# Last output tile, final norm and stores by token halves; another bank order ahead of the neighbourhood scores

## What was changed

The last tile of `w_down_2` (the eighth) is computed as two halves of 256 tokens, one after the other, in banks 1 and 2. Each half has its own scaling, addition, square, sum over features (banks 6 and 7), reciprocal root and output scaling; the sum of half 0 stands after the seventh of 16 steps of half 1. VectorE scales four tiles of half 0, then takes the last tile of half 1, then the rest. The stores become eight of half the tokens. In the neighbourhood block the values' two groups of six banks become 2 to 7 and 0 to 5, instead of 0 to 5 and 6, 7, 0 to 3.

```diff
@@ -163,7 +163,7 @@
     for ct in range(8, 16):
         S("na_w_qkv", (0,), 0, 8, plain(128 * ct), next(turn))
     for cg in range(2):
-        moving("na_w_qkv", (0,), D, 2048 + 512 * cg, 512, ((0, 1, 2, 3, 4, 5), (6, 7, 0, 1, 2, 3))[cg])
+        moving("na_w_qkv", (0,), D, 2048 + 512 * cg, 512, ((2, 3, 4, 5, 6, 7), (0, 1, 2, 3, 4, 5))[cg])
     turn = turns(6, 1)
     for ct in range(8):
         S("na_w_out", (0,), 0, 8, plain(128 * ct), next(turn))
@@ -568,6 +568,11 @@
         return RS2 if l else BRS0
+    LAST_BANKS, HALF_N = (1, 2), 256
+
+    def token_half(ap, n):
+        return ap[:, HALF_N * n:HALF_N * n + HALF_N]
+
     def halved(ap):
         return ap.rearrange("p (a k) -> p a k", a=2)
@@ -1108,6 +1113,35 @@
         conv_ffn(1, [SEGL], tables(), iter(()))
+
+        def final_sums(n):
+
+            p = bank(6 + n, ("ln", "fin2", n))
+            q.wait_ge(("sqacc", "mlp1", 6))
+            e.matmul(p[:, 0:HALF_N], ONES, token_half(SQ[0], n), start=True, stop=False, skip_group_check=True)
+            q.wait_ge(("sqh", n))
+            e.matmul(p[:, 0:HALF_N], ONES, token_half(SQ[1], n), start=False, stop=True, skip_group_check=True
+                     ).then_inc(q.did("sqhmm", n))
+
+        def last_down():
+
+            js = [chunk("w_down_2") for _ in range(2)]
+            for n in range(2):
+                p = bank(LAST_BANKS[n], ("evh", n))
+                for pi, i in enumerate(js):
+                    q.wait_ge(("hi", i), ("lo", i))
+                    for k in range(8):
+                        kk = 8 * pi + k
+                        q.wait_ge(("ul", 1, 1, kk))
+                        for ti, (w, xs) in enumerate(((WHI, U.hi), (WHI, U.lo), (WLO, U.hi))):
+                            m = e.matmul(p[:, 0:HALF_N], tiles(w, i)[:, k, :], token_half(xs[:, kk, :], n),
+                                         start=kk == 0 and ti == 0, stop=kk == 15 and ti == 2, skip_group_check=True)
+                        if n and kk == 6:
+                            final_sums(0)
+                m.then_inc(q.did("mmh", n))
+            for i in js:
+                q.note("mm", i)
+            final_sums(1)
         q.note("end_block1", "pe")
         def rotate(b, name, P, src, *ready):
@@ -1390,8 +1424,12 @@
                 def down(ct):
                     lin("w_down_2", U, lambda k: [("ul", l, half, k)], ONE, ((8, 0), (8, 8)))
-                if half:
-                    with_stats(f"mlp{l}", down, last=l == 1)
+                if half and l:
+                    for ct in range(7):
+                        down(ct)
+                    last_down()
+                elif half:
+                    with_stats(f"mlp{l}", down, last=False)
                 else:
                     for ct in range(8):
                         down(ct)
@@ -1852,13 +1890,6 @@
         conv_ffn(1, [SEGL], "na", tables(), iter(()))
-
-        def in_place(N_, stats, f):
-            ln_exp()
-            q.wait_ge(("sqmm", stats, 7, 0), *f)
-            e.activation(PRS, PS[6], ACT.Ln, scale=1.0 / D, bias=col("eps")).then_inc(q.did("ln", stats, 0))
-            q.wait_ge(("ln", stats, 0))
-            e.activation(PRS, PRS, ACT.Exp, scale=-0.5).then_inc(q.did("rs", N_))
         q.note("end_block1", "act")
@@ -2171,13 +2202,26 @@
                     if half and l == 0 and ct:
                         entry_high(1, "mlp0", ct - 1, [("upped", 0)])
-                if half:
-                    with_stats(f"mlp{l}", down, high=None if l else lambda k: entry_high(1, "mlp0", k, []))
+                if half and l:
+                    for ct in range(8):
+                        down(ct)
+                        if ct:
+                            stats_square("mlp1", ct - 1, None, [(lat(X, ct - 1), [("x", "mlp1", ct - 1, 0)])])
+                elif half:
+                    with_stats(f"mlp{l}", down, high=lambda k: entry_high(1, "mlp0", k, []))
                 else:
                     for ct in range(8):
                         down(ct)
         q.note("end_mlp2", "act")
-        in_place("fin2", "mlp1", fence("end_mlp2"))
+        for n in range(2):
+            rs = token_half(PRS, n)
+            q.wait_ge(("xh", n), ("sqacc", "mlp1", 6))
+            e.activation(token_half(SQ[1], n), token_half(lat(X, 7), n), ACT.Square).then_inc(q.did("sqh", n))
+            ln_exp()
+            q.wait_ge(("sqhmm", n))
+            e.activation(rs, PS[6 + n][:, 0:HALF_N], ACT.Ln, scale=1.0 / D, bias=col("eps")).then_inc(q.did("ln", "fin2", n))
+            q.wait_ge(("ln", "fin2", n))
+            e.activation(rs, rs, ACT.Exp, scale=-0.5).then_inc(q.did("rs", "fin2", n))
@@ -2681,11 +2725,6 @@
-        def in_place(N_, S, gname):
-            for k in range(8):
-                q.wait_ge(("rs", N_))
-                e.scalar_tensor_tensor(lat(X, k), lat(X, k), col(gname, k), PRS, ALU.mult, ALU.mult).then_inc(q.did("x", S, k))
-
         q.note("end_block1", "dve")
         def rotate(b, name, src, cos, sin, tmp, *free):
@@ -3018,13 +3057,35 @@
                     evac_u(jj, half)
                 for ct in range(8):
                     chunk("w_down_2")
+                    if (l, half, ct) == (1, 1, 7):
+                        chunk("w_down_2")
+                        break
                     add_down(f"mlp{l}" if half else f"mlph{l}", ct, chunk("w_down_2"), 8 * half + ct)
                     if half and l == 0 and ct:
                         entry_low(1, ct - 1)
             if l == 0:
                 entry_low(1, 7)
         q.note("end_mlp2", "dve")
-        in_place("fin2", "out", "final_norm")
+
+        def last_half(n):
+            t, x = token_half(UTMP[n], n), token_half(lat(X, 7), n)
+            q.wait_ge(("mmh", n), ("urs", 1), ("x", "mlp1", 6, 0))
+            e.tensor_tensor(t, PS[LAST_BANKS[n]][:, 0:HALF_N], token_half(URS, n), ALU.mult).then_inc(q.did("evh", n))
+            q.wait_ge(("evh", n))
+            e.tensor_tensor(x, x, t, ALU.add).then_inc(q.did("xh", n))
+
+        def scaled_out(n, ks):
+            for k in ks:
+                x = token_half(lat(X, k), n)
+                q.wait_ge(("rs", "fin2", n), *([("xh", n)] if k == 7 else []))
+                e.scalar_tensor_tensor(x, x, col("final_norm", k), token_half(PRS, n), ALU.mult, ALU.mult
+                                       ).then_inc(q.did("x", "out", k, n))
+
+        last_half(0)
+        scaled_out(0, range(4))
+        last_half(1)
+        scaled_out(0, range(4, 8))
+        scaled_out(1, range(8))
@@ -3227,10 +3288,12 @@
                 weights(at_sv + 3 * j + 8)
                 decay(j, ("ra", l, j - 1, 2, 0), ("ra", l, j - 1, 2, 1))
         weights(N)
-        for k in range(0, 8, 2):
-            q.wait_ge(("x", "out", k), ("x", "out", k + 1))
-            e.dma_start(out.rearrange("(k p) t -> p k t", p=128)[:, k:k + 2, :], X[:, k:k + 2, TC:]
-                        ).then_inc(q.lands(out_written, "out"), 16)
+        for n in range(2):
+            c0 = HALF_N * n
+            for k in range(0, 8, 2):
+                q.wait_ge(("x", "out", k, n), ("x", "out", k + 1, n))
+                e.dma_start(out.rearrange("(k p) t -> p k t", p=128)[:, k:k + 2, c0:c0 + HALF_N],
+                            X[:, k:k + 2, TC + c0:TC + c0 + HALF_N]).then_inc(q.lands(out_written, "out"), 16)
         q.wait_ge(("out",))
     def lat4(t, k):
```

## What the kernel has to compute

```python
def rmsnorm(x, g):
    xf = x.astype(jnp.float32)
    y = xf * lax.rsqrt(jnp.mean(xf * xf, axis=-1, keepdims=True) + EPS)
    return (y * g.astype(jnp.float32)).astype(x.dtype)
...
        h = rmsnorm(x, norm_mlp_g[l])
        x = x + jnp.square(jax.nn.relu(h @ w_up[l])) @ w_down[l]     # 1024 -> 4096 -> 1024
    return rmsnorm(x, final_norm_g)
```

```python
    q_l, k_l, v_l = jnp.split(h_lat @ w_qkv, 3, axis=-1)
    q_c, k_c, v_c = jnp.split(h_ctx @ w_qkv, 3, axis=-1)
    ...
        s_nb = jnp.einsum('bchd,bicjhd->bhcij', q_r, k_win)
        s_cx = jnp.einsum('bchd,blhd->bhcl', q_r, k_c)
```

## Baseline

| what | value |
|---|---|
| median of three runs | 3794.46 us |
| profiled execution | 3800.76 us, span 3799.0 us |
| granted clock, mean over the span | 0.99 |
| PE busy | 3704.2 us, 98% of the span |
| PEld busy (weight loads) | 2997.4 us, 79% |
| DVE busy | 1622.2 us, 43% |
| ACT busy | 1393.1 us, 37% |
| mean of a 128x128 weight load of `w_down_2` | 188 ns |
| stores of the output | 4 of 512.0 KB, 3.1 us each from issue to landing |

### Its profile

How to read it: one execution, slowest core, us unless ns; L and a number is a source line. 1 busy time by engine, 2 the same in 40 slices (tenths; PEclk the granted TensorE clock), 3 DMA queues, 4 the chain that set the end, 5 groups by cost and what they waited for, 6 DMA issues and landing times.

```text
span 3799.0 us, 45595 instructions
## 1 busy us (share of the span) xinstructions
PE 3704.2 (98%) x19204; PEld 2997.4 (79%) x19204; DVE 1622.2 (43%) x2573; ACT 1393.1 (37%) x2270; POOL 241.2 (6%) x197
## 2 busy tenths in 40 slices
PE   8998899999999999999999999999999999999998
PEld 6888878888887977888766778888886677888887
DVE  3217735423434155545564443333336444343333
ACT  3135533212224165323446442342325644234231
POOL 0000010000000001000100001110100000112011
PEclk8999999999999999999999999999999999999999
DMA  6320123343312222333321223323222122332322
GB/s 233 111 84 2 45 67 106 104 135 119 115 59 83 67 67 76 92 98 97 95 63 45 72 73 96 108 89 100 94 94 63 45 73 75 96 107 92 98 95 82
DMA packets 108701, 333.98 MB, mean 88 GB/s; under 512 B 11472, under 2 KB 26704, under 8 KB 108368
## 3 DMA queue, kind: packets, MB, share of 16 engines
q1 hardware_dynamic: 108496, 331.06, 27.6%
HBM read 327.35 MB, written 2.10 MB: 87 GB/s over the span
## 4 chain that ended last, share of the span: by engine, by line
PE 93%; DVE 3%; ACT 3%; DMA 1%; issue 1%; POOL 0%; SPq 0%; DVEq 0%; ACTq 0%
PE ps L638 69%; PE ps L691 6%; PE ps L674 2%; PE ps L739 1%; PE ps L1250 1%; PE ps L1090 1%; PE ps L919 1%; PE ps L1078 1%; PE ps L1069 1%; PE ps L851 1%; PE ps L892 1%; PE ps L1253 1%; PE ps L1294 1%; DMA aw<-ada_d 1%; PE ps L1308 1%
## 5 line engine op out<-in xcount | busy, mean ns | idle before, releaser
L2193 DVE TENSOR_TENSOR wlo<-raw,whi 128x1024 fp32r<-128x1024 f32 (+3 forms) x547 | 621.5, 1138 | 846.9 <-ACT whi L1414 846.4
L1414 ACT ACTIVATE whi<-raw 128x1024 fp32r<-128x1024 f32 (+3 forms) x547 | 526.2, 964 | 787.5 <-PE ps L638 617.9
L638 PE MATMUL ps<-bh,whi 128*128 128x512 f32 x1248 | 496.3, 398 | 0.1
L638 PE MATMUL ps<-bh,wlo 128*128 128x512 f32 x1248 | 486.5, 390 | 0.5 <-DVE wlo L2193 0.5
L638 PE MATMUL ps<-bl,whi 128*128 128x512 f32 x1248 | 486.3, 390 | 0.0
L638 PE MATMUL ps<-ah,whi 128*128 128x512 f32 (+2 forms) x1424 | 423.3, 356 | 0.2 <-ACT gv L1567 0.2
L638 PE MATMUL ps<-al,whi 128*128 128x512 f32 (+2 forms) x1424 | 417.7, 352 | 0.0
L638 PE MATMUL ps<-ah,wlo 128*128 128x512 f32 (+2 forms) x1424 | 415.0, 350 | 0.0
L638 PEld LDWEIGHTS ps<-bh,whi 128*128 128x128 f32 x1248 | 234.6, 188 | 58.9 <-issue 8.1
L638 PEld LDWEIGHTS ps<-ah,whi 128*128 128x128 f32 x1424 | 240.0, 188 | 51.1 <-issue 17.9
L638 PEld LDWEIGHTS ps<-bl,whi 128*128 128x128 f32 x1248 | 234.7, 188 | 50.8 <-issue 3.4
(11 more groups left out here) (394 smaller groups left out, 5969.6 us busy)
## 6 DMA issues: line engine op xcount, KB each, us to landing
raw<-weights_d SPq DMA_DIRECT2D x447, 512.0 KB, 3.5
aw<-ada_d SPq DMA_DIRECT2D x96, 512.0 KB, 3.7
raw<-weights_d SPq DMA_DIRECT2D x48, 256.0 KB, 2.6
raw<-weights_d SPq DMA_DIRECT2D x44, 192.0 KB, 2.3
x<-nab_d SPq DMA_DIRECT2D x24, 256.0 KB, 2.8
x<-x_t_d SPq DMA_DIRECT2D x4, 1024.0 KB, 5.5
dt<-rtab_d SPq DMA_DIRECT2D x16, 256.0 KB, 2.8
out_d<-x SPq DMA_DIRECT2D x4, 512.0 KB, 3.1
```

What stands on the lines that cost most here:

```text
L638: m = e.matmul(p[:, 0:n], tiles(w, i)[:, k, :], xs[:, x0 + k, c0:c0 + n], start=pi == 0 and k == 0 and ti == 0, stop=i == job and k == kt ...
L1414: e.activation(flat(WHI, j), raw(j), ACT.Copy).then_inc(q.did("hi", j))
L2193: e.tensor_tensor(flat(WLO, j), raw(j), flat(WHI, j).bitcast(F32), ALU.subtract).then_inc(q.did("lo", j))
```

## Timing with the edit

About level: a run takes 0.15% less time than it did.

The changed kernel took 3790.83 us (median of 22 runs, 3788.03 to 3797.96), the kernel before 3797.36 us over its 22 runs; one of these took 13156.18 us, far outside all others, and hardly moves the median. The ratio is 0.9985, with a 95% interval of 0.9978 to 0.9991: 5.7 us less, between 3.4 and 8.4 (the two medians themselves lie 6.5 us apart). The forecast was 3790.3 us, 4.1 us less than the 3794.46 us that three runs of the kernel before had given.

The account below looks back on a forecast made before the run. TensorE, busy for 98% of the span, was taken to bound the kernel. About 3.1 us net at the tail and 1.0 us before the scores summed to 4.1 us less, 3790.3 us, range 3787.0 to 3794.5.

Parts of the forecast that it names:

- The chain to the second root and the eight scalings: Behind the last output matmul: root of half 1 after about 3.0 us instead of 4.7, eight scalings 3.3 instead of 5.4.
- The last store: At the end of the span, where 4.0 us follow the scalings: half as large, for perhaps 0.3 us less.
- 0.4 us for 96 matmuls of 256 tokens: Last output tile on TensorE: two matmuls of 256 tokens take 0.236 us against 0.227 for one of 512, 0.4 us more.
- 0.6 us for the sum of half 0: Last output tile on TensorE: summing half 0 over features in the middle of half 1 adds 0.6 us.
- the net of the end: Tail behind the last output matmul: 4.1 us less before TensorE's added costs, about 3.1 us less after them.
- The strongest way to a slower kernel: Last tile's 96 matmuls: weight loads of 188 ns don't hide, 18.0 us instead of 10.9, time about 3797 us.
- Half 0 fits beside half 1: Last output tile: half 0's work fits beside half 1's matmuls and into VectorE's wait for the second root.
- The pause before the scores: Before the first neighbourhood scores: a 2.25 us wait for bank 1, emptied second instead of fourth, 1.0 us earlier; VectorE, ScalarE can follow.

## Afterwards

### Why the prediction was right, and which term was off

The main cause of the gain is the end of the kernel. From VectorE's step on the last tile but one to the end of the span the kernel took 24.98 us before and 21.29 us after, and with the halves at the end alone, the bank order of before, it took 21.33 us. The shorter pause before the neighbourhood scores adds 1.0 us. Together the traces show 4.7 us; the times give 5.7 us, between 3.4 and 8.4.

- **The forecast of 3790.3 us, 4.1 us less, range 3787.0 to 3794.5.** Measured 3790.83 us, in the range, and within 0.2% as thought likeliest. The direction was right too. That the time was met within 0.5 us is partly luck: the forecast started from 3794.46 us, the median of three runs, and 22 runs of the same kernel gave 3797.36 us. By the gain, which doesn't depend on the start, 4.1 us were forecast where the traces show 4.7 and the ratio 5.7 us.

- **The chain to the second root and the eight scalings would shorten by 1.7 and 2.1 us.** They did: 4.74 to 3.08 us and 5.39 to 3.25 us. The steps of 256 elements took 0.42 to 0.43 us on VectorE and 0.42 us on ScalarE, as estimated; only the first step of the root took 0.47 us, and the sum over features behind the last square 0.70 us instead of the 0.6 us assumed.

- **The last store is half as large, for perhaps 0.3 us.** This term was mis-sized: 3.97 us fell to 2.59 us, 1.38 us less. The forecast looked at one store and not at the queue ahead of it, and took too little for its size. Before, the four stores of 512 KB all came behind the root, 1.3 us apart, and the DMA engines were busy for 99% of 5.4 us at 374 GB/s; the fastest landed in 2.8 us and the slowest in 3.5 us, the median in 3.1 us. Halved stores, half of them gone before the second root, land in 2.2 us, the slowest in 2.7 us. As an estimate from these, size is worth 0.6 us (2.8 to 2.2) and the queue most of the rest. With scalings and stores alone by halves in the kernel before, the last scaling was followed by 2.76 us, 1.21 us less, so the smaller stores bring most of this term. With four whole stores put back into the changed kernel, all behind the second root, the end took 24.17 us instead of 21.29: that costs 2.9 us, most of the gain. The Trainium skill, page "DMA: Bandwidth & Descriptors", section on the anatomy of one DMA, gives a fixed part of about 2.0 us plus the bytes over 436 GB/s (stated for DMAs issued by GpSimd; these are issued by SyncE); as an estimate by that page a store of 512 KB takes 3.2 us and one of 256 KB 2.6 us. The traces have 3.1 and 2.2 us as medians; the measurement decides for the small one. Neither number holds once stores stand in a longer queue: with the four whole stores put back the median was 4.0 us.

- **TensorE pays 0.4 us for 96 matmuls of 256 tokens and 0.6 us for the sum of half 0.** It paid 1.49 us: the 96 take 11.5 us, 0.6 us more than 10.9, and the sum 0.86 us, since each of its two products is recorded as two matmuls of 0.215 us. Both terms were short. For the first the forecast's own pace of "about 0.12 us" gives 0.6 us, as measured (2 x 0.12 less 0.227, 48 times); it went on with 0.236 us for two instead of 0.24. Together they take back half of what the store brought beyond the forecast. So the net of the end is 3.7 us where 3.1 was forecast.

- **The strongest way to a slower kernel: weight loads of 188 ns that don't hide behind matmuls of 256 tokens alone.** It didn't come about. A load still lasts 0.19 us in the records, but loads start every 0.12 us, with the matmuls, and so overlap each other in the records. The Trainium skill, page "TensorE: Matmul & The Clock Gate", step-by-step section, says that the next weights load while the current matmul runs, and its section on weight loads has columns over 1.2 GHz, an estimate of 107 ns for 128 columns. By that estimate a load fits under a matmul of 256 tokens. The pace of 0.120 us agrees with that; the recorded 0.19 us of a load does not, and here it says nothing of the pace.

- **Half 0 fits beside half 1.** It did, and that was worth its price. With the sum of half 0 behind the matmuls of half 1, and its scalings behind the last tile, TensorE was done 0.85 us earlier and the end still took 22.48 us, 1.2 us more. With the last tile in whole matmuls and everything else by halves it took 23.07 us, and with only the scalings and stores by halves, behind one root over all tokens, 24.80 us, next to nothing.

- **The pause before the scores would shrink by 1.0 us and the others follow.** It went from 2.25 to 1.27 us, with the bank order alone as well, and stayed at 2.25 us with the halves at the end alone; from the first to the last score it took 94.3 us before and after and with either part alone.

What stays open: the times differ by more than the 4.7 us that the traces show of the change, and the two profiled spans by 11.6 us. The rest of the spans, 6.9 us, lies in stretches of lower granted clock far from the change (0.94 against 0.97 over 180 us of the first mixer, the gated linear attention). With only the scalings and stores by halves, which leaves the kernel unchanged up to the last root, the profiled execution reached VectorE's step on the last tile but one 5.9 us earlier than that of the kernel before, so as much can lie between two executions without any change ahead of the end. The interval of the ratio holds 4.7 us, so no further cause is needed. It isn't excluded either: the mean granted clock was 0.9916 over the 22 runs of the changed kernel and 0.9902 over 33 runs of the kernel before on another occasion (0.9909 with the bank order alone, 0.9908 with the end alone), and by an estimate from the traces only 0.0005 of that is the shorter end, where TensorE stands idle at the lower clock (8.0 us before, 3.9 us after). Whether the change shifts how often such stretches occur is not shown.

### What to carry to other kernels

At the end of this kernel the engines wait for each other in a chain, and splitting the last tile brought 3.7 us: 1.8 us by letting its first half run through norm, scaling and store under the matmuls of the second, and 1.9 us by halves of norm, scaling and stores behind a whole tile. Small scalings and stores behind one root over all tokens gave 0.2 us. Count the bytes of the last stores against what the DMA engines move (2.1 MB at 371 GB/s is 5.6 us) before shortening the compute ahead of them: with all stores behind the last root, 0.6 us of the 2.1 us saved on the scalings were seen. Give a following stage the banks that are emptied first; here that took 1.0 us off for a change of two tuples.

### What the runs showed of the hardware

- Matmuls of 256 tokens, each with its own 128x128 weight load, keep a pace of 0.120 us, against 0.227 us for 512 tokens: halving the tokens costs 6% more TensorE time (11.5 us for 96 instead of 10.9 us for 48), although a load is recorded with 0.19 us.
- With stores of 512 KB from SBUF the DMA engines were busy all the time at 371 to 374 GB/s. The fastest landed in 2.8 us, but of four close behind each other one took 5.0 us; 256 KB land in 2.2 us, of which 0.7 us would be data at 371 GB/s (an estimate).
- With eight stores of 256 KB issued 0.79 us apart, behind one root, the DMA engines were just as busy (a share of 1.01 over 5 us) at only 330 GB/s, and they landed in 2.2 to 2.8 us. The last four stores of the changed kernel ran so too (330 GB/s at a share of 1.00).
- In a kernel whose TensorE is 98% busy the granted clock still falls to half, the lower of its two levels (1.2 GHz), for short stretches: before the change 0.83 over the 20 us in which the first model's second feed-forward starts. There TensorE had waited 3.9 us for VectorE, and its first matmuls of 512 tokens followed each other every 0.43 us instead of 0.227 us. The runs of one kernel differ in such stretches and by up to 10 us in time (3788.03 us at a mean clock of 0.993, 3797.96 us at 0.990), more than twice the 4.7 us that the traces show of this change.
